# Down projection of the last two FFN column groups in one PSUM accumulation, and VectorE for most of the final results

## What was changed

The last two groups' down projections become one stage after the last gate/up stage: a unit accumulates the six tiles of group 2 and the six of group 3 in one bank, and one residual add follows. The four weight slots are loaded in the order of use. In the final norm the lag of the norm matmul falls from 3 units to 2, the squares lie in another place, the ring of output tiles has 8 instead of 16, and GpSimd multiplies only two results, both of the last piece.

```diff
@@ -278,9 +278,10 @@
             return t
 
         NT_N = norm_temps(94208, (86016, 102400), "n")
-        NOT = 16
+        NOT = 8
         ot_i = {"i": 0}
         otile_sem = [dsem("d_ot%d" % i) for i in range(NOT)]
+        NT_F = norm_temps(94208, (O_H + 16384 - M, O_H + 24576 - M), "f")
         otile = [f32ap(O_H + i * 2048, TU) for i in range(NOT)]; B_ot = [xbuf("ot%d" % i, O_H + i * 2048, 2048) for i in range(NOT)]
         O_CVP, O_GCS, O_ACC, O_V = 16384, 32896, 36992, 81152
         CW = 2 + S
@@ -465,7 +466,7 @@
             return xs[:, (r * KD + k) * TU + c0:(r * KD + k) * TU + c0 + n], (B_xs[k][r] if n == TU else B_xq[k][c0 // 256])
 
         def norm_apply(p, pi, k, mode, last=False):
-            t = NT_N
+            t = NT_F if mode == "final" else NT_N
             r, c0, n = p
             rstd, B_rstd = t.rstd[pi % 2][:, 0:n], t.B_rstd[pi % 2]
             xk, B_x = xpiece(k, p)
@@ -473,12 +474,12 @@
                 o = ot_i["i"] % NOT
                 ot_i["i"] += 1
                 ot = otile[o][:, 0:n]
-                if k in ((1, 4, 6) if last else (2, 6)):
+                if last and k in (1, 5):
                     TT(ot, xk, rstd, ALU.mult, [B_x, B_rstd], [B_ot[o]], eng="pool")
                     ACT(ot, ot, AF.Copy, [B_ot[o], B_vec], [B_ot[o]], scale=vcol(C_GF + k))
                 else:
                     STT(ot, xk, vcol(C_GF + k), rstd, ALU.mult, ALU.mult, [B_x, B_rstd, B_vec], [B_ot[o]])
-                sch.dma("act" if last and k in (1, 4, 6) else "sp", otile_sem[o],
+                sch.dma("act" if last and k in (1, 5) else "sp", otile_sem[o],
                         lambda e: e.dma_start(out=outT3[:, k, r * TU + c0:r * TU + c0 + n], in_=ot), reads=[B_ot[o]])
             else:
                 gcol, shcol = 8, 24
@@ -937,45 +938,49 @@
                     if (j, r) not in gu_done:
                         gu_unit(g, j, r)
 
-            def down_stage(g, last):
-                j0, j1 = FGROUPS[g]
-                nk = j1 - j0
-                slots = []
-                for half in range(2):
-                    slot = ffn_slots[fs["i"] % 4]
-                    fs["i"] += 1
-                    load_slot(slot, wd_d[g * 2 + half], ncols=3072)
-                    slots.append(slot)
-
-                def unit(m, p):
-                    r, c0, n = p
+            def wd_slot(g, half):
+                slot = ffn_slots[fs["i"] % 4]
+                fs["i"] += 1
+                load_slot(slot, wd_d[g * 2 + half], ncols=3072)
+                return slot
+
+            def down_unit(parts, m, p):
+                r, c0, n = p
+                b = next_bank()
+                out = bank[b][:, 0:n]
+                prs, rd = [], []
+                for (g, slots) in parts:
+                    j0, j1 = FGROUPS[g]
                     slot = slots[m // 4]
-                    b = next_bank()
-                    out = bank[b][:, 0:n]
-                    prs = [(slot_ap[slot][:, kk * 512 + (m % 4) * 128: kk * 512 + (m % 4 + 1) * 128],
-                            abuf[g % 2][:, kk * S + r * TU + c0: kk * S + r * TU + c0 + n]) for kk in range(nk)]
-                    sch.pe_group([lambda e, lt=lt, rh=rh, kk=kk: e.matmul(out, lhsT=lt, rhs=rh, start=(kk == 0), stop=(kk == nk - 1))
-                                  for kk, (lt, rh) in enumerate(prs)],
-                                 reads=[B_ab[g % 2][kk][r] for kk in range(nk)] + [slot_buf[slot]], writes=[B_bank[b]])
-                    xk, B_x = xpiece(m, p)
-                    STT(xk, out, mod[:, 40 + m:41 + m], xk, ALU.mult, ALU.add, [B_bank[b], B_mod, B_x], [B_x])
-
-                if not last:
-                    for m in range(KD):
-                        for r in range(NR):
-                            unit(m, (r, 0, TU))
-                else:
-                    pieces = [(r, 0, TU) for r in range(NR - 1)] + [(NR - 1, 0, 256), (NR - 1, 256, 256)]
-                    norm_pipe(pieces, [(m, pi) for pi in range(len(pieces)) for m in range(KD)], unit, "final", lag=3)
+                    rd += [B_ab[g % 2][kk][r] for kk in range(j1 - j0)] + [slot_buf[slot]]
+                    prs += [(slot_ap[slot][:, kk * 512 + (m % 4) * 128: kk * 512 + (m % 4 + 1) * 128],
+                             abuf[g % 2][:, kk * S + r * TU + c0: kk * S + r * TU + c0 + n]) for kk in range(j1 - j0)]
+                nk = len(prs)
+                sch.pe_group([lambda e, lt=lt, rh=rh, kk=kk: e.matmul(out, lhsT=lt, rhs=rh, start=(kk == 0), stop=(kk == nk - 1))
+                              for kk, (lt, rh) in enumerate(prs)], reads=rd, writes=[B_bank[b]])
+                xk, B_x = xpiece(m, p)
+                STT(xk, out, mod[:, 40 + m:41 + m], xk, ALU.mult, ALU.add, [B_bank[b], B_mod, B_x], [B_x])
+
+            def down_stage(g):
+                parts = [(g, [wd_slot(g, 0), wd_slot(g, 1)])]
+                for m in range(KD):
+                    for r in range(NR):
+                        down_unit(parts, m, (r, 0, TU))
+
+            def down_last():
+                s = [wd_slot(g, half) for half in range(2) for g in (2, 3)]
+                parts = [(2, [s[0], s[2]]), (3, [s[1], s[3]])]
+                pieces = [(r, 0, TU) for r in range(NR - 1)] + [(NR - 1, 0, 256), (NR - 1, 256, 256)]
+                norm_pipe(pieces, [(m, pi) for pi in range(len(pieces)) for m in range(KD)],
+                          lambda m, p: down_unit(parts, m, p), "final", lag=2)
 
             gu_stage(0)
             gu_stage(1)
-            down_stage(0, False)
+            down_stage(0)
             gu_stage(2)
-            down_stage(1, False)
+            down_stage(1)
             gu_stage(3)
-            down_stage(2, False)
-            down_stage(3, True)
+            down_last()
 
         s_xr = [dsem("d_xr%d" % r) for r in range(NR)]
         stages()
```

## The computation

```python
h2 = _modulate(_rmsnorm(x, norm2_g[l]), sh2, sc2)
gu = h2 @ w_gu[l]
f_g, f_u = jnp.split(gu, 2, axis=-1)
ffn = (jax.nn.silu(f_g) * f_u) @ w_down[l]        # 2816 -> 1024
x = x + gt2[:, None, :] * ffn
...
return _rmsnorm(x, final_g)                       # x * rsqrt(mean(x*x)) * g
```

## Baseline

| what | value |
|---|---|
| time, median of 3 runs | 940.73 us (940.08 to 943.42) |
| the profiled execution: its time, its span | 942.92 us, 941.4 us (slowest core; others from 936.0) |
| TensorE busy | 892.4 us (95%) |
| VectorE, ScalarE, GpSimd busy | 465.7, 315.5, 44.8 us |
| share of TensorE on the chain that ended last | 88% |
| down projection matmuls (line 957) | x752, 159.1 us |
| residual add from PSUM, 256 columns, VectorE | x16, mean 471 ns |
| norm's square, 256 columns, ScalarE | x16, mean 411 ns |
| granted TensorE clock of the slowest core, 836 to 883 and 913 to 932 us | 1.00 and 0.91 |

### Profiler output for the unedited kernel

One profiled execution on the slowest core, in us unless ns is written; L12 is line 12 of the kernel. 1 busy time (PEld: TensorE's weight loads), 2 busy tenths in 40 slices (PEclk: granted clock), 3 DMA queues, 4 the chain that ended last, 5 costly groups with the idle time before them and its releaser, 6 DMA issues.

```text
span 941.4 us, 13253 instructions; the slowest of 8 cores (936.0 to 941.4 us)
## 1 busy us (share of the span) xinstructions
PE 892.4 (95%) x4476; PEld 404.3 (43%) x4476; DVE 465.7 (49%) x697; ACT 315.5 (34%) x485; POOL 44.8 (5%) x71
## 2 busy tenths in 40 slices
PE   3589999999999999999999999999999999999994
PEld 0133444444444444444444444444444444444453
DVE  3845645676656566646542221462224522235587
ACT  3554766555522222237741111101110011110264
POOL 0000000000000000000110000000000000000022
PEclk9689999999999999999999999999999999999997
DMA  8984389250647725284007112240122211110046
GB/s 258 285 212 124 84 152 176 58 102 23 179 117 252 214 91 157 68 197 117 0 1 135 34 34 46 45 78 5 31 45 45 45 34 34 34 34 1 1 155 204
DMA packets 29156, 91.94 MB, mean 98 GB/s; under 512 B 3233, under 2 KB 13729, under 8 KB 24866
## 3 DMA queue, kind: packets, MB, share of 16 engines
q1 hardware_dynamic: 23474, 59.13, 20.3%
q0 software_dynamic: 5184, 31.57, 19.0%
q10 hardware_dynamic: 432, 0.39, 0.1%
HBM read 105.73 MB, written 8.39 MB: 121 GB/s over the span
## 4 chain that ended last, share of the span: by engine, by line
PE 88%; DMA 5%; DVE 2%; ACT 2%; issue 1%; SPq 1%; DVEq 0%; ACTq 0%
PE ps L349 67%; PE ps L957 16%; DMA arena<-wada 5%; PE ps L647 3%; ACT arena L328 1%; PE ps L510 1%; DVE arena L335 1%; DVE arena L331 1%; ACT L328 1%; SPq L418 1%; PE ps L584 0%; PE ps L442 0%; SPq L364 0%; DVEq L139 0%; DVE arena L459 0%
## 5 line engine op out<-in xcount | busy, mean ns | idle before, releaser
L349 PE MATMUL ps<-arena 128*128 128x512 bf16 (+1 forms) x3044 | 671.3, 382 | 7.0 <-ACT arena L328 4.2
L349 PEld LDWEIGHTS ps<-arena 128*128 128x128 bf16 (+1 forms) x3044 | 299.2, 98 | 371.5 <-issue 17.2
L331 DVE TENSOR_TENSOR arena<-ps,arena 128x512 bf16<-128x512 f32 (+1 forms) x156 | 107.7, 691 | 309.5 <-PE ps L349 226.4
L335 DVE SCALAR_TENSOR_TENSOR arena<-ps,arena 128x512 f32<-128x512 f32 (+2 forms) x216 | 156.4, 729 | 94.9 <-PE ps L957 42.8
L328 ACT ACTIVATE arena<-arena 128x512 bf16<-128x512 f32 (+4 forms) x224 | 138.0, 649 | 166.5 <-DVE arena L335 92.1
L328 ACT ACTIVATE arena<-ps 128x512 f32<-128x512 f32 x110 | 65.2, 594 | 301.8 <-PE ps L349 301.4
L957 PE MATMUL ps<-arena 128*128 128x512 bf16 (+1 forms) x752 | 159.1, 368 | 0.0
L328 ACT ACTIVATE arena<-ps,arena 128x512 f32<-128x512 f32 (+1 forms) x125 | 81.9, 687 | 129.3 <-PE ps L349 118.2
L957 PEld LDWEIGHTS ps<-arena 128*128 128x128 bf16 x752 | 74.0, 99 | 79.5
L331 DVE TENSOR_TENSOR arena<-arena 128x512 f32<-128x512 f32 (+3 forms) x138 | 90.8, 678 | 29.1 <-ACT arena L328 15.9
L338 DVE SCALAR_TENSOR_TENSOR arena<-arena 128x1024 f32<-128x1024 f32 x48 | 58.0, 1220 | 9.6 <-DMA arena<-wada 8.7
(11 more groups left out here) (19 smaller groups left out, 46.5 us busy)
## 6 DMA issues: line engine op xcount, KB each, us to landing
arena<-wada SPq DMA_DIRECT2D x48, 512.0 KB, 6.5
arena<-w POOLq DMA_DIRECT2D x21, 1024.0 KB, 9.7
arena<-arena SPq DMA_DIRECT2D x64, 130.0 KB, 2.8
arena<-xc SPq DMA_DIRECT2D x8, 1024.0 KB, 9.9
arena<-xc SPq DMA_DIRECT2D x4, 2048.0 KB, 16.2
arena<-wd POOLq DMA_DIRECT2D x8, 768.0 KB, 6.8
outT<-arena SPq DMA_DIRECT2D x24, 256.0 KB, 2.6
arena<-w POOLq DMA_DIRECT2D x6, 512.0 KB, 9.9
```

The source lines that it names most:

```text
L331: sch.op(eng, lambda e: e.tensor_tensor(out=out, in0=in0, in1=in1, op=op), reads=reads, writes=writes)
L335: sch.op("dve", lambda e: e.scalar_tensor_tensor(out=out, in0=in0, scalar=scalar, in1=in1, op0=op0, op1=op1), reads=reads, writes=writes)
L349: fns.append(lambda e, lt=lt, rh=rh, i=i: e.matmul(bank[b], lhsT=lt, rhs=rh, start=(i == 0), stop=(i == n - 1)))
```

## On the chip

New time over old: 0.9933, so faster.

The kernel after the change takes 935.32 us (median of 5 runs, 933.86 to 936.44), the kernel before 940.73 us (by now also 5 runs, 940.08 to 943.42). The ratio over the runs is 0.9933, 95% interval 0.9919 to 0.9946; the two medians alone would give 0.9942. Each experiment was compared with the kernel before run at the same time, which took 942.28 us beside the first three and 942.10 us beside the last two. The profiled execution of after spans 933.8 us on its slowest core (core 4), where before it was 941.4 us (core 1).

The account below looks back on a forecast made before the run. TensorE sets the last stage until the two 256-column pieces, where VectorE's 1.20 us a unit exceeds TensorE's 0.77. Gains of 4.5 (perhaps 3.5) and 1.7 us, summed as 5 to 6 of 940.7, gave 935.2 us, range 932.8 to 937.8.

Parts of the forecast that it names:

- The main cause: In the 256-column pieces, merging lengthens TensorE's unit from 0.77 to 1.43 us, above VectorE's 1.20.
- the same in number: In the down projections, the change leaves the number of matmuls as it is.
- VectorE's debt for a unit: In the 256-column pieces VectorE owes each unit 0.47 us of add and 0.73 of final result, 1.20 us.
- The waits as the price: In the 256-column pieces TensorE waits for the squares; 4.5 us lost there come back, perhaps 3.5 on cores keeping their clock.
- both terms: At the end: 4.5 us from TensorE's earlier finish, and another 1.7 us from VectorE having no backlog then.
- The step that failed: In the 256-column pieces, cores that kept their clock gain perhaps 3.5 us instead of 4.5.
- its multiplication makes matters worse: In the 256-column pieces, beside GpSimd's multiplication a final result on VectorE took 1.85 us instead of 0.73.
- The last results, "no change": At the end, six results on VectorE instead of five, with less disturbance: no change in time.
- the 32 residual adds saved: In the down projections, the 32 saved residual adds lie off the path and gain nothing.
- Its way to a slower kernel: Fourth weight slot's load must land within about 10.8 us; at 20 us TensorE waits 9, time 945; slower 0.03.
- The terms given as 5 to 6 us: At the kernel's end: 4.5 us, perhaps 3.5 on some cores, plus 1.7 us, summed as 5 to 6 of 940.7.

Follow-up runs that it names:

- the first three: Kernel after with only the merge kept: 936.29 us; kernel before with GpSimd's share changed: 941.50 us; kernel before without third piece's six VectorE results: 939.43 us.
- the last two: Kernel with the merge alone, but merged in the last piece only: 936.97 us; merged in the first three pieces only: 942.32 us.

## Afterwards

### Why the prediction was right

**The main cause: the 256-column units became long enough for VectorE.** The last 512 positions are worked in two pieces of 256 columns, sixteen units in all. With only these sixteen units merged, and the first three pieces' down projections left apart, the kernel took 936.97 us, ratio 0.9942 (0.9922 to 0.9961), against 0.9933 for the whole change; with only the first three pieces merged it took 942.32 us, ratio 1.0007 (0.9992 to 1.0021). The kernel before took 942.10 us beside these two. Counted from a core's first down matmul of the last two groups, VectorE began the last piece's results after 98.4 us before, 92.6 us with the change, 92.4 us with the last piece merged, and 97.4 us with the first three. TensorE's unit of 256 columns was 0.77 us before and is 1.42 us now. The columns that TensorE works are the same in all. The matmuls are not, as the prediction had it, the same in number, but 800 instead of 752; with a busy time of 157.9 us against 159.1 that cost nothing.

**VectorE's debt for a unit.** The prediction set 0.47 us for the residual add and 0.73 us for a final result, 1.20 us, against TensorE's 0.77. The direction was right; the size was too high, since durations of following operations overlap. In starts the pair costs 0.40 + 0.66 = 1.06 us, and with GpSimd's share alone changed TensorE's units came just 1.06 us apart. Both figures lie between 0.77 and 1.42, so the conclusion held. The prediction also missed two things that make VectorE late. One is a backlog. In the third piece a unit takes 1.51 us of TensorE and 2 x 0.66 us of VectorE, which leaves 0.2 us a unit to catch up with what VectorE lost while it waited for the second piece's reciprocal root. Its first add of the fourth piece starts 2.46 us behind the piece's first matmul before the change, and 1.38 us with twelve matmuls a unit in the third piece, where the last results began 1.1 us sooner. The other is the order on VectorE: before the change it stood idle for 1.59 us, waiting for the third piece's root, while three finished units lay ready to be added. The wait is still there after the change, 1.37 us, but then TensorE finishes four units, and not eight, before the root is there, and one of them waits. The longer units cure the pace and the wait together. No run changed VectorE's order alone, so how the gain divides between the two is not shown.

**The waits as the price.** The prediction expected TensorE to end 4.5 us sooner, 3.5 on cores that kept their clock, and VectorE's last results to follow TensorE's end 1.7 us more closely. On the core that it was read from, TensorE ended 94.1 - 89.8 = 4.3 us sooner, and the way from there to the last results fell from 4.35 to 2.84 us, by 1.5: near both terms. On the four cores that had kept their clock TensorE ended 3.6 us sooner, as forecast, but the way behind it fell by 2.2 us. So the start of the last results moved by 5.8 to 5.9 us on every core. The step that failed is that a core's clock would change its gain. VectorE set the end of this part on every core, whatever TensorE did; see the last section.

**GpSimd.** That its multiplication makes matters worse is seen, 1.85 us for a result instead of 0.73, but it is worth little: with its share alone changed the kernel took 941.50 us, ratio 0.9993 (0.9980 to 1.0006), and the last results began 0.1 to 0.3 us sooner. With the merge and all of GpSimd's multiplications kept, the result still took 1.85 us and TensorE had no wait. The Trainium skill, in "SBUF — State Buffer", section "Who interferes with whom", says that a VectorE instruction with two SBUF inputs contends with a GpSimd instruction that reads SBUF, and that one with at most one, outside VectorE's 2-port modes, does not; the trace agrees: the result reads two tiles in SBUF and took 1.85 us, while an add from PSUM in the midst of GpSimd's work took 0.47 us, its usual time.

**The last results, "no change".** This term was put at nothing and was not: from VectorE's start on the last piece's results to the end of the span it took 6.7 to 7.5 us before and 6.0 to 6.6 us now, 0.8 us less in the median of the cores. With the merge alone it stayed at 6.5 to 7.5 us, and with GpSimd's share alone it was 6.4 to 7.4, a median of 6.6 against 7.0 and 6.2. So part of the 0.8 goes with giving GpSimd two results instead of three, of which ScalarE's copy and store follow one by one. Whether the rest goes with the norm matmul's lag or with the smaller ring of output tiles was not tried.

**The residual adds and the slot.** The prediction put the 32 residual adds saved off the path, and they are: with 24 of them saved and the last piece as before, nothing was won. Its way to a slower kernel was the load of the fourth weight slot, which comes free only with the last gate/up matmul and might have landed too late. It landed within 7.2 us of its issue, 2.9 us before its first reader.

That the forecast of 935.2 us lies 0.1 us from the 935.32 measured is in part luck. The terms given as 5 to 6 us were 5.8 in the trace, and 0.8 us came from a term put at nothing, 6.6 in all, while the medians differ by 5.4 us.

### What to carry to other kernels

Where TensorE's chain runs unit by unit with a consumer behind it, compare the consumer's time for a unit, in starts and not in durations, with TensorE's, stage by stage: VectorE, busy for 49% of the whole span, still set the end of this kernel. If the consumer's time is the longer one only at the end, lengthen TensorE's units there by work that must be done anyway, here by keeping back the matmuls of an earlier stage for the pieces that are cut small. Saving work of that consumer in stages where it had room won nothing here.

### What I had not expected of the hardware

The lower clock cost nothing here. In the kernel before, four cores show a mean granted clock of 0.90 over the 256-column pieces and four show 1.00. On core 1 it was 0.50, the lower of the clock's two levels (1.2 of 2.4 GHz), from 924.2 to 927.0 us, and 1.00 behind that; from 919.8 to 924.2 us TensorE had waited much and been busy for 1.93 us. A unit's six matmuls took 1.49 us there instead of 0.82:

```profile
924.32 1.49 PE L957 MATMUL ps<-arena 128*128 128x256 bf16 x6
```

The windows view, cores 1 and 6 (us, then busy time and count of PE, PEld, DVE, ACT, POOL, then the clock, the share of DMA, GB/s):

```profile
core 1: us, PE busy (x) PEld busy (x) DVE busy (x) ACT busy (x) POOL busy (x), PEclk, DMA share, GB/s
...
913.00:932.00 19.00, 15.05 (x115) 11.52 (x113) 16.39 (x31) 11.32 (x26) 4.53 (x4) 0.91 0.60 203
...
core 6: us, PE busy (x) PEld busy (x) DVE busy (x) ACT busy (x) POOL busy (x), PEclk, DMA share, GB/s
...
913.00:932.00 19.00, 14.10 (x112) 10.19 (x110) 16.39 (x31) 11.31 (x26) 4.53 (x4) 1.00 0.63 208
```

The first down matmul of the last two groups on core 6, and the start of its last results:

```profile
835.67 46.78 PE L957 MATMUL ps<-arena 128*128 128x512 bf16 x216
```

```profile
934.12 3.56 DVE L335 SCALAR_TENSOR_TENSOR arena<-arena 128x256 f32<-128x256 f32 x5 [0.99 <-ACT arena L328]
```

The 256-column pieces took TensorE 17.0 us on core 1 and 16.3 us on core 6. The last results start 934.12 - 835.67 = 98.45 us behind the first matmul on core 6 and 98.44 us on core 1. What core 1 lost by its clock came off the way from TensorE's last unit to VectorE's last results, 4.35 us there and 5.06 us on core 6. The prediction, which gave a core with a full clock a smaller gain, counted the lost clock as if it had moved the end. In the kernel after, where TensorE does not wait, the clock granted from 902 to 925 us is 1.00 on seven cores and 0.99 on the eighth.
